# A trunk of four layers in split float32: token columns as 512 latents, two shift columns and 128 context columns, with another order at the hand-overs

### Which function is being tuned?

```python
def trunk(x, cond, ctx_k_cache, ctx_v_cache, weights):
    ...
    for i in range(DEPTH):
        kind, j = i % N_MIXERS, i // N_MIXERS
        sh1, sc1, g1, sh2, sc2, g2 = ada_mods(cond, ada_w[i], ada_b[i])
        h = modulate(rmsnorm(x, norm_mix[i]), sh1, sc1)
        ...
        x = x + g1 * mix
        h = modulate(rmsnorm(x, norm_ffn[i]), sh2, sc2)
        x = x + g2 * conv_ffn(h, ffn_w_in[i], ffn_conv_w[i], ffn_conv_b[i], ffn_w_out[i])

def conv_ffn(h, w_in, conv_w, conv_b, w_out):
    u = h @ w_in
    up = jnp.pad(u, ((0, 0), (1, 1), (0, 0)))
    u = up[:, :-2] * conv_w[0] + up[:, 1:-1] * conv_w[1] + up[:, 2:] * conv_w[2] + conv_b
    gate, val = jnp.split(u, 2, axis=-1)
    return (jax.nn.silu(gate) * val) @ w_out
```

### What was edited?

The columns become 512 latents, two shift columns, 128 context columns, with `MAIN` 512 and `TAIL` 130. The matmuls of a step become 512, 512, 2x130, 512 and 130 columns. In a `plain` unit (the last before a norm) the 2x130 one is two of 130 that accumulate, and the copy and the addition of the low half are left out. In the first pairs a pair's own tiles are made in its own turn, the sum of squares and the turn back of the first norm come earlier, and `ada_bias` and `gains` are loaded ahead of `x`. At the hand-overs after the attention and Fourier mixers and between layers ScalarE and VectorE make the activation tiles in another order. The inverse of the RMS is broadcast by the transpose's access pattern where it has one column.

```diff
-LAT0, CTX0 = 1, 514
+LAT0, CTX0 = 0, 514
 NT = 642
-TAIL = 256
-MAIN = NT - TAIL
+MAIN = 512
+TAIL = NT - MAIN
...
-SHIFT_AT = (0, CTX0 - 1)
-SHIFTS = slice(0, CTX0, CTX0 - 1)
+SHIFT_AT = (MAIN, MAIN + 1)
+SHIFTS = slice(MAIN, CTX0)
...
-        COND_CONSTS = ((cond_act, "cond"), (pick, "pick"))
-        CONSTS = ((ada_bias, "ada_bias"), (gains, "gains"), (pool_scale, "pool_scale"),
+        COND_CONSTS = ((cond_act, "cond"), (pick, "pick"), (ada_bias, "ada_bias"), (gains, "gains"))
+        CONSTS = ((pool_scale, "pool_scale"),
...
-            def products(par, kk, b, first, last):
+            def products(par, kk, b, first, last, plain=False):
 
 
                 main, wide = ps[:, 2 * par, 0:MAIN], ps[:, 2 * par + 1, :]
                 wh, wl = w_hi[par][:, kk, :], w_lo[par][:, kk, :]
+                if plain:
+                    for n, (w, part) in enumerate(((wh, 0), (wh, 1), (wl, 0))):
+                        pe.matmul(main, w, b[:, part, 0:MAIN], start=(first and n == 0), stop=(last and n == 2))
+                        mm = pe.matmul(wide[:, 0:TAIL], w, b[:, part, MAIN:NT], start=(first and n == 0),
+                                       stop=(last and n == 2))
+                    return mm
                 pe.matmul(main, wh, b[:, 0, 0:MAIN], start=first, stop=False)
                 pe.matmul(main, wh, b[:, 1, 0:MAIN], start=False, stop=False)
-                pe.matmul(wide, wh, b[:, :, MAIN:NT], start=first, stop=last, skip_group_check=True)
+                pe.matmul(wide[:, 0:2 * TAIL], wh, b[:, :, MAIN:NT], start=first, stop=last, skip_group_check=True)
                 pe.matmul(main, wl, b[:, 0, 0:MAIN], start=False, stop=last)
                 return pe.matmul(wide[:, 0:TAIL], wl, b[:, 0, MAIN:NT], start=False, stop=last,
                                  skip_group_check=True)
...
-            def turn_back(r):
+            def turn_back(r, cols=1):
...
-                    mm = pe.transpose(out, inv_wide[:, tb, :], ident[:])
+                    src = inv_rms[:, tb, 0:1].broadcast_to((P, P)) if cols == 1 else inv_wide[:, tb, :]
+                    mm = pe.transpose(out, src, ident[:])
...
                 ada_turn(j)
+                if j == FIRST_PAIRS - 2:
+                    sum_squares(0, False)
+                if j == FIRST_PAIRS - 1:
+                    pe.wait_ge(const_in, 16 * len(CONSTS))
+                    turn_back(0)
                 if j:
                     first_unit_tiles(j - 1)
-            pe.wait_ge(const_in, 16 * len(CONSTS))
-            sum_squares(0, False)
...
-            def update(u, par, o, gate):
+            def update(u, par, o, gate, plain=False):
 
                 dve.wait_ge(unit_done, u + 1)
-                for at, n, src, cnd in ((LAT0, MAIN - LAT0, ps[:, 2 * par, LAT0:MAIN], 0),
-                                        (MAIN, LAT0 + LAT - MAIN, tail[par][:, 0:LAT0 + LAT - MAIN], 0),
-                                        (CTX0, CTX, tail[par][:, CTX0 - MAIN:NT - MAIN], 1)):
-                    if at == MAIN:
-                        add_tails(u, par)
+                end = ps[:, 2 * par + 1, 0:TAIL] if plain else tail[par][:]
+                for at, n, src, cnd in ((LAT0, LAT, ps[:, 2 * par, :], 0), (CTX0, CTX, end[:, CTX0 - MAIN:TAIL], 1)):
+                    if cnd:
+                        if plain:
+                            dve.sem_inc(tail_added, 1)
+                        else:
+                            add_tails(u, par)
...
             for j in range(FIRST_PAIRS):
                 ada_copy(j, 2 * j + 2)
-                if j == 0:
-                    dve.wait_ge(x_in, 16)
-                else:
-                    gained_low(0, False, range(CT * j - CT, CT * j))
                 first_mods(j)
...
+                gained_low(0, False, range(CT * j, CT * j + CT))
+                if j == FIRST_PAIRS - 2:
+                    invert(0, 1)
...
-                    for n in range(12, 20):
-                        if n == 18:
-                            gain(layer, True)
-                        if n == 19:
-                            gained_low(layer, True, range(KT - 1))
-                        update(u0 + n, n % 2, n - 12, gate)
-                        split_next(u0 + n)
+                    mixed(u0 + 12, layer, gate)
...
+            def mixed(ul, layer, gate):
+
+                for n in range(KT - 1):
+                    if n == KT - 2:
+                        gain(layer, True)
+                    update(ul + n, n % 2, n, gate)
+                    if n == KT - 2:
+                        gained_low(layer, True, (0,))
+                    split_next(ul + n)
+                gained_low(layer, True, range(1, 4))
+                update(ul + KT - 1, 1, KT - 1, gate, True)
+                gained_low(layer, True, range(4, KT))
+                split_next(ul + KT - 1)
```

More of the change, by code:

```diff
@@ L220, in build @@
         inv_made = sem("inv_made")
-        inv_small = sem("inv_small")
         inv_turned = sem("inv_turned")
@@ L515, in products, with unit @@
                                  skip_group_check=True)
-            def unit(u, par, k, rhs, ready=None, prior=None, middle=None, at=None, frees=False):
+            def unit(u, par, k, rhs, ready=None, prior=None, middle=None, at=None, frees=False, plain=False):
                 pe.wait_ge(lo_made, u + 1)
@@ L527, in unit @@
                         ready(kk)
-                    mm = products(par, kk, rhs(kk), kk == 0, kk == k - 1)
+                    mm = products(par, kk, rhs(kk), kk == 0, kk == k - 1, plain)
                     if frees and kk < k - 1:
@@ L602, in turn_heads @@
             def turn_heads(layer, i):
-                turn_back(RMS0[layer] + 1 + i)
+                turn_back(RMS0[layer] + 1 + i, 2)
             def chunk_turn(c):
@@ L650, in _ @@
                     first_tile(s, kk)
-                    if (s, kk) == (1, KT - 2):
-                        turn_back(0)
             for layer, kind in enumerate(KINDS):
@@ L746, in _ @@
                     for n in range(12, 20):
-                        unit(u0 + n, n % 2, KT, h_tiles, None, (u0 + n) // 2, frees=(n == 19))
+                        unit(u0 + n, n % 2, KT, h_tiles, None, (u0 + n) // 2, frees=(n == 19),
+                             plain=(n == 19))
                 elif kind == "pool":
@@ L834, in _ @@
                     for n in range(KT):
-                        unit(u0 + n, n % 2, KT, h_tiles, None, (u0 + n) // 2, frees=(n == KT - 1))
+                        unit(u0 + n, n % 2, KT, h_tiles, None, (u0 + n) // 2, frees=(n == KT - 1),
+                             plain=(n == KT - 1))
                 last = layer + 1 == DEPTH
@@ L870, in _ @@
                     unit(ub + 2 * HALF + 1, 1, HALF, f_tiles, None, (ub + 2 * HALF) // 2)
-                    with pe.Fori(0, KT // 2 - 1) as i:
+                    with pe.Fori(0, KT // 2 - 2) as i:
                         for n in range(2):
@@ L874, in _ @@
                             unit(u, n, HALF, f_tiles, None, i + (ub + 2 * HALF + 2) // 2)
+                    for n in range(KT - 2, KT):
+                        u = ub + 2 * HALF + n
+                        unit(u, n % 2, HALF, f_tiles, None, u // 2, plain=(half and n == KT - 1))
         @block.scalar
@@ L889, in tail_copy, with no_tail, split_next @@
                 act.activation(tail_low[par][:], ps[:, 2 * par + 1, TAIL:2 * TAIL], ACT.Copy).then_inc(tail_copied, 1)
-            def split_next(u):
-                tail_copy(u, u % 2)
+            def no_tail(u):
+                wait_taken(act, u - 1)
+                act.sem_inc(tail_copied, 1)
+            def split_next(u, plain=False):
+                if plain:
+                    no_tail(u)
+                else:
+                    tail_copy(u, u % 2)
                 if u + 2 < len(units):
@@ L963, in norm @@
                     gained(layer, second, range(first, KT))
-                root(rms_base(layer, second), sum_done, m + 1, 1.0 / D, 1)
+                if m:
+                    root(rms_base(layer, second), sum_done, m + 1, 1.0 / D, 1)
             def shifted(layer, tiles):
@@ L991, in _ @@
                 square_tile(0, False, kk)
+            gained(0, False, (2, 3))
+            root(0, sum_done, 1, 1.0 / D, 1)
+            gained(0, False, range(4, KT))
             act.wait_ge(const_in, 16 * len(CONSTS))
-            gained(0, False, range(2, KT))
             for layer, kind in enumerate(KINDS):
@@ L1088, in _ @@
                 if kind != "pool":
[L1089 to L1092, removed]
+                    ul = u0 + MIX_UNITS[kind] - KT
+                    for n in range(KT - 2):
+                        split_next(ul + n)
                         square_tile(layer, True, n)
-                    norm(layer, True, KT - 1)
+                    tail_copy(ul + KT - 2, 0)
+                    gained(layer, True, (0,))
+                    split_hi(ul + KT, 0, KT, (ul + KT) // 2)
```

(47 more changed lines are left out.)

### What did one profiled run look like?

One profiled execution on the slowest core, in us unless ns is written; L12 is line 12 of the kernel. 1 busy time (PEld: TensorE's weight loads), 2 busy tenths in 40 slices (PEclk: granted clock), 3 DMA queues, 4 the chain that ended last, 5 costly groups with the idle time before them and its releaser, 6 DMA issues.

```text
span 2813.1 us, 45646 instructions
## 1 busy us (share of the span) xinstructions
PE 2704.3 (96%) x17020; PEld 2445.0 (87%) x17020; DVE 1696.9 (60%) x3149; ACT 1261.6 (45%) x2212; POOL 123.1 (4%) x146
## 2 busy tenths in 40 slices
PE   6989999999998999999899999999998999999999
PEld 4966898999897899989779899988997788999998
DVE  3788466547736774566434675477367947754772
ACT  3478355324425552343323553245245935532441
POOL 1000100000011000000101000000100010000000
PEclk9999999999999999999999999999999999999999
DMA  7133243233321442333202343343221011221222
GB/s 266 56 110 121 84 143 134 103 117 141 139 71 56 147 148 85 142 133 124 75 0 68 121 149 110 108 143 136 67 80 45 2 46 60 75 87 63 69 84 79
DMA packets 62459, 280.24 MB, mean 100 GB/s; under 512 B 7392, under 2 KB 9568, under 8 KB 49632
## 3 DMA queue, kind: packets, MB, share of 16 engines
q1 hardware_dynamic: 62304, 278.05, 28.4%
HBM read 274.87 MB, written 3.15 MB: 99 GB/s over the span
## 4 chain that ended last, share of the span: by engine, by line
PE 80%; DVE 11%; ACT 4%; issue 3%; SPq 0%; DMA 0%; DVEq 0%; POOL 0%; ACTq 0%; POOLq 0%
PE ps L512 17%; PE ps L510 14%; PE ps L511 13%; PE ps L513 13%; PE ps L514 9%; PE ps L623 3%; PE ps L725 2%; PE ps L711 2%; PE ps L823 2%; ACT conv_out L1113 1%; DVE conv_out L1528 1%; DVE conv_out L1526 1%; PE ps L696 1%; PE ps L571 1%; DVE prob L1423 1%
## 5 line engine op out<-in xcount | busy, mean ns | idle before, releaser
L512 PE MATMUL ps<-h,w_hi 128*128 128x512 f32 x1792 | 710.3, 396 | 0.0
L510 PE MATMUL ps<-h,w_hi 128*128 128x386 f32 x1792 | 620.1, 346 | 11.5 <-DVE h L1238 4.2
L511 PE MATMUL ps<-h,w_hi 128*128 128x386 f32 x1792 | 611.4, 341 | 0.0
L513 PE MATMUL ps<-h,w_lo 128*128 128x386 f32 x1792 | 607.1, 339 | 0.0
L889 ACT ACTIVATE tail_low<-ps 128x256 f32<-128x256 f32 x288 | 109.9, 382 | 960.4 <-PE ps L514 960.3
L514 PE MATMUL ps<-h,w_lo 128*128 128x256 f32 x1792 | 510.2, 285 | 0.0
L514 PEld LDWEIGHTS ps<-h,w_lo 128*128 128x128 f32 x1792 | 338.3, 189 | 80.8
L1169 DVE TENSOR_TENSOR w_lo<-w_raw,w_hi 128x1024 fp32r<-128x1024 f32 (+1 forms) x288 | 377.8, 1312 | 29.5 <-ACT w_hi L884 24.7
L510 PEld LDWEIGHTS ps<-h,w_hi 128*128 128x128 f32 x1792 | 343.9, 192 | 40.7 <-issue 30.8
L511 PEld LDWEIGHTS ps<-h,w_hi 128*128 128x128 f32 x1792 | 340.9, 190 | 0.0
L512 PEld LDWEIGHTS ps<-h,w_hi 128*128 128x128 f32 x1792 | 339.1, 189 | 0.0
(11 more groups left out here) (130 smaller groups left out, 3528.6 us busy)
## 6 DMA issues: line engine op xcount, KB each, us to landing
ada_w<-in_ada_w SPq DMA_DIRECT2D x90, 1024.0 KB, 5.5
w_raw<-in_w_in SPq DMA_DIRECT2D x176, 512.0 KB, 3.5
w_raw<-in_w_out SPq DMA_DIRECT2D x64, 704.0 KB, 4.1
w_raw<-in_w_qkv SPq DMA_DIRECT2D x24, 512.0 KB, 3.6
w_raw<-in_w_o SPq DMA_DIRECT2D x16, 512.0 KB, 3.6
first_w<-in_ada_w SPq DMA_DIRECT2D x6, 1024.0 KB, 14.1
w_raw<-in_w_fnet SPq DMA_DIRECT2D x8, 512.0 KB, 3.5
x<-in_x SPq DMA_DIRECT2D x1, 2568.0 KB, 10.3
```

Of the source, the lines that this page charges most:

```text
L510: pe.matmul(main, wh, b[:, 0, 0:MAIN], start=first, stop=False)
L511: pe.matmul(main, wh, b[:, 1, 0:MAIN], start=False, stop=False)
L512: pe.matmul(wide, wh, b[:, :, MAIN:NT], start=first, stop=last, skip_group_check=True)
L513: pe.matmul(main, wl, b[:, 0, 0:MAIN], start=False, stop=last)
```

### How fast was the old version?

| | |
|---|---|
| median of three runs | 2817.14 us (2816.77 to 2817.75) |
| the profiled execution's own time | 2814.92 us |
| its span in the profile | 2813.1 us |
| TensorE (PE) busy | 2704.3 us, 96%, 17020 matmuls |
| VectorE (DVE) busy | 1696.9 us, 60% |
| ScalarE (ACT) busy | 1261.6 us, 45% |
| PE's share of the chain that ended last | 80% |
| five matmuls of a step, count of steps | 1792 on `h`, 704 on `f` |
| granted TensorE clock | 0.982 of full speed |
| idle time before the first matmul of a step (L510), on `h` and on `f` | 11.5 us and 4.1 us |
| chain of waits, at 28.21 us: VectorE's two `gained_low` tiles (DVE h L1238 x2) | 2.22 us |
| chain of waits, at 38.09 us and at 45.35 us: the same for later pairs | 0.93 us each |

### What was predicted before the run?

The prediction took TensorE to bound the kernel and summed 2817 + 95 + 8 + 6 - 10 = 2916 us, range 2855 to 2965, with chances of 0.15 faster, 0.05 the same and 0.80 slower.

### What happened to the run time?

The edit cost 3.3% of the run time.

The changed kernel took 2911.41 us, median of four runs (2908.39 to 2911.59), beside 2817.44 us for the kernel before: a ratio of 1.0333, 95% interval 1.0317 to 1.0348. It is slower by 94 us. The profiled execution has a span of 2909.5 us.

What follows compares the result with a forecast made beforehand.

Steps and rivals of the forecast that it cites:

- TensorE bounds the kernel, and other engines' savings in the units are worth nothing: Whole kernel: TensorE is busy 96% of the span, while the other engines have slack in the units.
- the 130-column matmul waits for a load of 0.108 us: Shortest matmul of each step: its weight load can't be hidden, so a step loses about 0.038 us, plus 95 us.
- another 8 for the 512-column starts: Starts of 512-column matmuls: rounding in them allows another 0 to 25 us, taken as 8.
- the two terms: Steps: plus 95 us for the load at the short matmul and plus 8 for rounding in the 512-column starts.
- The size of the load, from three rows: Weight loads: one-column matmuls every 0.10 us and loads of 110 and 189 ns put 128 columns at 0.105 us.
- The plain units add one more short matmul in 68 steps, plus 6 us: Plain units: one more short matmul in 68 steps, about 0.09 us each, plus 6 us.
- The start and the hand-overs give back 10 us: Start and hand-overs: earlier tiles, shorter norm waits and shorter tails take 10 us off; idle there is 15.6 us.
- The strongest way to the other side: Steps: load hidden behind 512-column neighbours, columns alone count, hand-overs give 12 us: 2805 us; faster had chance 0.15.
- a short fp32r matmul at a lower rate: Short matmul: reduced rate, worse than the sum by up to some hundred us; a small part of the upper tail.

### Why was the prediction right in its cause, and where its terms were off?

The main cause is the load of weights behind the shortest matmul. Every matmul of a step here brings 128 columns of weights, whose load starts when the matmul ahead starts and takes the array about 0.11 us. A matmul of 256 columns, 0.12 us to the next start, hides it; one of 130 columns, with 0.06 us of work, does not, and the matmul behind it comes 0.053 us late. With the widths alone changed the kernel took 2921.8 us, plus 105. With the load behind the short matmul halved it took 2786.6 us in place of 2911.4, and with the same number of loads halved one place earlier, behind a matmul of 512 columns, 2908.1.

- **TensorE bounds the kernel, and other engines' savings in the units are worth nothing: right.** VectorE was busy 51 us less and ScalarE 30 us less, and the time rose by 94 us.
- **The columns and matmuls of a step stay, but the 130-column matmul waits for a load of 0.108 us, 0.038 us a step, plus 95 us, and another 8 for the 512-column starts: right in its mechanism, too small in its size.** The slot of the short matmul came out near the forecast, at 0.114 us (0.061 to the next start, and 0.053 that the next matmul of 512 columns takes longer than its 0.2335). But 130 columns that wait for nothing take 0.061 us and not 0.07, as the run with the halved load shows, so the load costs 0.053 us, or 129 us over 2428 steps; halving it gave 125. The 8 us for the 512-column starts did not come: with the halved load a step took 0.883 us, less than the 0.888 before. In sum a step went from 0.888 to 0.934 us, by 0.046, which is 115 us over 2496 steps where the two terms have 103. With the widths alone changed the kernel lost 105, as about 10 came back in the waits between steps. That 103 and 105 lie so close is luck in part.
- **The size of the load, from three rows: confirmed in its result.** One-column matmuls every 0.10 us, and loads of 110 ns at 32 columns and 189 at 128, gave 0.105 us for 128 columns. The 0.10 was a mean over ten such matmuls, and the first distance pulls it down: that is 0.03 us and the other eight are 0.111 or 0.112, about the slot measured here. From the load behind the short matmul to the next load it is 0.108 us. With 64 columns of weights the next load followed 0.06 us later, and with 66 moving columns in place of 130 the time stayed at 2908.5 us. The Trainium skill, "TensorE: Matmul & The Clock Gate", section "LDWEIGHTS (loading the stationary operand)", gives the load in ns as its columns divided by 1.2; by it 128 columns would be about 107 ns, an estimate. The traces agree: 0.108 us from load to load behind the short matmul. The Trainium skill, "TensorE: Matmul & The Clock Gate", section "Back-to-back issue gap", has about 81 ns for each matmul of 128 columns in a stream of load and matmul pairs; here the short pair takes 114 ns with fp32r weights, and the measurement decides.
- **The plain units add one more short matmul in 68 steps, plus 6 us: not isolated.** The trace fits: a 130 and a 512 take 0.345 us together from start to start, three such pairs make 1.04 us, 0.10 over a usual step, 7 us in 68. No run took them alone.
- **The start and the hand-overs give back 10 us: this term was mis-sized, and half of its reason was wrong.** By the steps alone, 2428 usual ones and 68 plain ones, the kernel should have lost 122 us and it lost 94, so some 28 us came back, an estimate. About 10 of them the widths give back by themselves. The order took 10.4 us off the widths alone (2921.8 to 2911.4), and that is net of the plain units' 7. With the old widths put back in the changed kernel, where a plain step takes 0.89 us and costs nothing more, it gained 10.5. The prediction counted on the first pairs' tiles made earlier at the start, and that gave nothing: with the old widths the third unit began at 59.2 us, before at 58.0. The first two tiles, 2.22 us, were on the chain there too, and the next two took 3.56 us on it, before 0.93. The gain came from the hand-overs inside the layers, 2 to 4 us each after the attention and Fourier mixers in that run. In the changed kernel TensorE waited for the sum of squares 2 times, 7.6 us, before 6 times, 17.7 us.
- **A part that the prediction did not have is the clock.** At the hand-over after the Fourier mixer TensorE stood idle for 2.95 us in the kernel before, and was granted 0.50 of its clock, 1.2 GHz, for the 6 us from 1553 us. In the changed kernel that wait is gone and it was granted 1.00 there (1602 to 1616 us). Over the whole run it was granted 0.986, with the widths alone 0.983; over 2910 us that is worth up to 9 us, an estimate. So a part of the 10.4 us can be the clock's.
- **The strongest way to the other side, the load hidden by its neighbours of 512 columns, 2805 us: fell.** In no row of the traces did a load start before the matmul ahead of it, so the slack of an earlier matmul was of no use. That the other reading, a short fp32r matmul at a lower rate, is wrong too is shown by the halved load and by the 66 columns.

### What carries over to other kernels?

Count each matmul as the longer of its own columns and the load of the next one's weights, which runs behind it: the sum of columns says nothing if one piece is shorter than that load (here 0.06 for 0.11 us). To split 642 columns, 386 and 256 was better than 512 and 130 by 105 us, since no piece was below the load. Measure a small term against a matmul that waits for nothing: 0.07 in place of 0.061 us for 130 columns made the forecast loss of a step 0.038 us and not 0.053. Look for the stall not at the short matmul but in the one behind it, as a duration longer than that of its equals.

### What did the runs show of the hardware that was not expected?

- The stall is booked to the next matmul: the mean of 512 columns behind a 130-column one was 450 ns, elsewhere 396; behind 66 columns it was 478.
- A matmul of 260 columns took 0.123 us from start to start, one of 256 0.121. No fixed part for each matmul showed: 512 columns took 0.233 us, 386 took 0.176, and 130 with the halved load behind them 0.061, all 0.46 to 0.47 ns a column. The prediction had 0.43 and 15 ns a matmul.
- A load of 64 columns of weights (136 ns in the record) fitted behind 130 moving columns: the next start came 0.05 to 0.06 us later and a step took 0.883 us, a little less than the 0.888 with the old widths.
- Ten one-column matmuls with full weights started 0.112 us apart at the full clock and 0.213 us apart at 1.2 GHz, behind a wait of 2.95 us: 2.29 us in all in place of 1.17.
